# Decoder step with 32 experts: expert loop on TensorE written out, first shift and scale in two halves, 8 KB pieces for the down weights

## What was changed

Three edits together. (1) TensorE's loop of six turns is written out as Python code, so that each of the 30 experts has instructions of its own and waits on constants; the loop over the items of an expert stays, and so do the loops of the other engines. (2) The first 2048 columns of `ada_w` are reordered on the host so that each half of them holds shift and scale for half of the model width; each half is streamed, multiplied, transposed and used separately, with half of the `w_in` pieces between them; the first two `w_in` pieces go to buffers outside the ring. `cT` and `xT` (in two parts) are issued by SyncE ahead of the weights, and most constants come later. The blocks `hq0`..`hf1` are computed in two parts, rows 0 to 511 first. (3) A partition of a down piece gets rows `2p` and `2p + 1`, 8 KB in one run; the transposes of the activation take every second column to match.

```diff
-            with pe.Fori(0, (E - 2) // TURNOF) as turn:
-                _, n = nc.values_load_multi_w_load_instructions(itemtab[0:1, ds(turn * TURNOF + 2, TURNOF + 1)],
+            for p0 in range(2, E, TURNOF):
+                _, n = nc.values_load_multi_w_load_instructions(itemtab[0:1, p0:p0 + TURNOF + 1],
                                                                 engines=[mybir.EngineType.PE], min_val=0, max_val=NI - 1)
                 for x in range(TURNOF):
                     with pe.Fori(n[x], n[x + 1]) as i:
-                        item(i, 2 + x, turn)
+                        item(i, p0 + x)
```

```diff
-                    src = a["exp_w_dn"][0, ds(e, 1), k * P:(k + 2) * P, :].rearrange("a (k p) c -> p (a k) c", p=P)
+                    src = a["exp_w_dn"][0, ds(e, 1), k * P:(k + 2) * P, :].rearrange("a (p k) c -> p (a k) c", p=P)
...
-                    last = nc.tensor.transpose(banks[2][:, x * P:(x + 1) * P], actb[:, x * P:(x + 1) * P], ident)
+                    last = nc.tensor.transpose(banks[2][:, x * P:(x + 1) * P], actb.rearrange("p (f x) -> p x f", x=2)[:, x, :], ident)
```

```diff
@@ sync: order of the first transfers
-            ada(0)
-            w_in(0)
+            sp.dma_start(cT, a["cT"]).then_inc(c_landed, 16)
+            for x in range(2):
+                sp.dma_start(xT[:, 4 * x:4 * x + 4, :], a["xT"][:, 4 * x:4 * x + 4, :]).then_inc(x_landed[x], 16)
+            ada_half(0)
+            for s in range(2):
+                sp.dma_start(early_w[s], w_first(s)).then_inc(early_landed[s], 16)
+            ada_half(1)
+            for s in range(2, 4):
+                stream(w_first(s), pair(n))
+            sp.dma_start(consts[:, NFIRST:NCONST], a["consts"][:, NFIRST:NCONST]).then_inc(rest_landed, 16)
             ada(1)
@@ tensor
+            def ada_half(h):
+                b = open_turn(f"ada{'AB'[h]}")
+                for k in range(DC):
+                    if k % 2 == 0:
+                        landed(pe, slot[0])
+                    for g in range(4):
+                        last = mm(b[32 * g:32 * g + 32, 0:256], cpad[:, k, :], pair(slot[0])[:, k % 2, g * 256:(g + 1) * 256],
+                                  start=(k == 0), stop=(k == DC - 1))
...
-            ada(0, input_squares)
+            input_squares()
+            ada_half(0)
             pe.wait_ge(consts_landed, 32)
-            ada_flip(0)
...
-            group(0)
+            half_flip(0)
+            for name in first_names[:NOW]:
+                first_block(name, range(0, 4))
+            ada_half(1)
+            for name in first_names[NOW:6]:
+                first_block(name, range(0, 4))
+            half_flip(1)
+            for name in first_names[:6]:
+                first_block(name, range(4, DC))
+            for name in first_names[6:]:
+                first_block(name, range(0, DC))
@@ vector
-            step(TT(hT[:, :, :], xT[:, :, :], spread(r0), ALU.mult))
-            add_mod_bias(0)
-            dve.wait_ge(taken["v"], taken_count(TURN["adaT0"]))
-            step(gain(8, "norm1"))
-            modulate(8, 0, h_ready, True)
+            for h in range(2):
+                step(TT(hT[:, 4 * h:4 * h + 4, :], xT[:, 4 * h:4 * h + 4, :], r0.unsqueeze(1).broadcast_to([P, 4, T]), ALU.mult))
+                half_mod_bias(h)
+                step(gain(8, "norm1", 4 * h, 4 * h + 4))
+                modulate(8, 0, h_ready, 4 * h)
+            lower_bounds()
```

More of the change, by code:

```diff
@@ L71, in _constants @@
     put("ident", np.eye(P))
+    put("eps", np.full((P, 1), EPS, np.float32))
     put("before", (i[:, None] < i[None, :]).astype(np.float32))
@@ L91, in _constants @@
     put("seq9", (np.arange(NROW)[:, None] == 1 + j[None, :] // TSQ).astype(np.float32))
-    put("eps", np.full((P, 1), EPS, np.float32))
     put("head_col", np.tile((np.arange(96 + P) == 96).astype(np.float32), (P, 1)))
@@ L98 @@
 NCONST = CONSTS.shape[1]
+NFIRST = P + 1
 VEC = {"ada_b": (0, 48), "norm1": (48, 8), "norm2": (56, 8), "final": (64, 8), "lb": (72, 8),
@@ L132, in blocks @@
         return [b[0] for b in GROUPS[g][2]]
-    first = ["ss1", "ada0", "adaT0"] + blocks(0) + ["ada1"] + blocks(1) + ["adaT1", "ada2", "adaT2"]
-    out = [(n, o, (6 - (len(first) - 1 - i)) % 7) for i, (n, o) in enumerate(owned(first))]
+    out = [(n, o, bank) for (n, o), bank in zip(owned(["ss1", "adaA", "adaTA", "adaB", "adaTB"]), (7, 6, 7, 6, 7))]
+    out += [(n, o, i) for i, (n, o) in enumerate(owned(blocks(0)))]
+    first = ["ada1"] + blocks(1) + ["adaT1", "ada2", "adaT2"]
+    out += [(n, o, (6 - (len(first) - 1 - i)) % 7) for i, (n, o) in enumerate(owned(first))]
     out += [(n, o, 5 + i % 2) for i, (n, o) in enumerate(owned(sum((FILL[k] for k in FILL if k[0] < 4), [])))]
@@ L164, in slot_plan @@
     last = [g[2][-1][0] for g in GROUPS]
-    groups = ([("ada0", 8), (last[0], 4), ("ada1", 8), (last[1], 4), ("ada2", 8)] + [(n, 4) for n in last[2:]]
+    groups = ([("adaA", 4), ("adaB", 4), (last[0], 2), ("ada1", 8), (last[1], 4), ("ada2", 8)] + [(n, 4) for n in last[2:]]
               + [("bh7", 2), ("bg7", 2), ("out7", 4)])
@@ L178 @@
 NPRE = len(PLAN)
-GROUP_SLOT = [8, 20, 32, 36, 40, 44]
+GROUP_SLOT = [None, 18, 30, 34, 38, 42]
+NOW = 5
 IT_SLOTS = 12
@@ L231, in build @@
         gla = early(6 * T).rearrange("p (a u t) -> p a u t", a=3, u=2)
+        early_w = [arena[:, 6 * H * T + m * SLOT:6 * H * T + (m + 1) * SLOT].rearrange("p (k c) -> p k c", k=2) for m in range(2)]
         def late(s):
@@ L336, in build @@
         taken = {"v": sem("turn_taken_by_vector"), "s": sem("turn_taken_by_scalar")}
-        x_landed, c_landed, consts_landed, w2_landed = sem("x_landed"), sem("c_landed"), sem("consts_landed"), sem("w2_landed")
+        x_landed, early_landed = [sem("x_landed0"), sem("x_landed1")], [sem("early_landed0"), sem("early_landed1")]
+        c_landed, consts_landed, w2_landed, rest_landed = sem("c_landed"), sem("consts_landed"), sem("w2_landed"), sem("rest_landed")
         router_landed, bgu_landed, bdn_landed = sem("router_landed"), sem("bgu_landed"), sem("bdn_landed")
@@ L451, in ada, with w_first @@
                     stream(a["ada_w"][0, k * P:(k + 1) * P, i * SLOT:(i + 1) * SLOT], ring[:, n % NSLOT, :])
+            def ada_half(h):
+                for s in range(4):
+                    stream(a["ada_w"][0, 2 * s * P:(2 * s + 2) * P, h * D:(h + 1) * D].rearrange("(k p) c -> p k c", p=P), pair(n))
+            def w_first(s):
+                return a["w_in"][0, 2 * s * P:(2 * s + 2) * P, 0:D].rearrange("(k p) c -> p k c", p=P)
             def w_in(gi):
@@ L552, in _ @@
             pool.dma_start(w2[:, :], a["gla_w2"]).then_inc(w2_landed, 16)
-            pool.wait_ge(h_ready, 1)
+            wait_filled(pool, "hf3")
             load_state(0)
@@ L605, in open_turn, with ada_half, half_flip, ada @@
                 return banks[bank]
-            def ada(i, between=None):
+            def ada_half(h):
+                b = open_turn(f"ada{'AB'[h]}")
[5 more added lines that the diff above has]
+                                  start=(k == 0), stop=(k == DC - 1))
+                    if k % 2:
+                        last.then_inc(slot_used if k < DC - 1 else turn_filled, 1)
+                        slot[0] += 1
+            def half_flip(h):
+                b = open_turn(f"adaT{'AB'[h]}")
+                wait_taken(pe, TURN[f"ada{'AB'[h]}"])
+                for j in range(2):
+                    last = nc.tensor.transpose(b[:, j * P:(j + 1) * P], modsb[:, j * P:(j + 1) * P], ident)
+                last.then_inc(turn_filled, 1)
+            def ada(i):
                 b = open_turn(f"ada{i}")
                 for k in range(DC):
-                    if k == 4 and between:
-                        between()
                     landed(pe, slot[0])
@@ L629, in input_squares, with first_block @@
                 b = open_turn("ss1")
-                mm(b[:, 0:T], ones[:, :], hT[:, 0, :], start=True, stop=True).then_inc(turn_filled, 1)
+                mm(b[:, 0:T], ones[:, :], hT[:, 0, :], start=True, stop=False)
+                mm(b[:, 0:T], ones[:, :], hT[:, 1, :], start=False, stop=True).then_inc(turn_filled, 1)
+            first_names = [x[0] for x in GROUPS[0][2]]
+            def first_block(name, ks):
+                i = first_names.index(name)
+                b = open_turn(name) if ks[0] == 0 else bank_of(name)
+                for k in ks:
+                    if i == 0 and k % 2 == 0:
+                        if k < 4:
+                            pe.wait_ge(early_landed[k // 2], 16)
+                        else:
+                            landed(pe, slot[0] + k // 2 - 2)
+                        pe.wait_ge(h_ready, 1 + k // 2)
+                    w = early_w[k // 2] if k < 4 else pair(slot[0] + k // 2 - 2)
+                    ins = mm(b[:, 0:T], w[:, k % 2, i * P:(i + 1) * P], hT[:, k, :], start=(k == 0), stop=(k == DC - 1))
+                    if k == DC - 1:
+                        ins.then_inc(turn_filled, 1)
```

(89 more changed lines are left out.)

## What the kernel has to compute

```python
mod = (silu(c) @ ada_w + ada_b)                  # 1024 x 6144: six vectors per sequence
sh1, sc1, gt1, sh2, sc2, gt2 = split(mod, 6)
h = rmsnorm(x, n1) * (1.0 + sc1) + sh1
z = h @ w_in                                     # 1024 x 5648: hq, hf, hi, hg, gq, gk, gv, gr, gg, ma, mb
...                                              # two gated recurrences, merged, one output projection
x = x + gt1 * (merged @ w_out)
h2 = rmsnorm(x, n2) * (1.0 + sc2) + sh2
for e in range(32):                              # top 4 of 32, weights combine[:, e]
    gu = h2 @ w_gu[e] + b_gu[e]                  # 1024 x 2048, 8 MB
    gate, up = minimum(gu[:, :1024], 7), clip(gu[:, 1024:], -7, 7)
    act = (up + 1) * gate * sigmoid(1.702 * gate)
    out += combine[:, e] * (act @ w_dn[e] + b_dn[e])   # 1024 x 1024, 4 MB
y = rmsnorm(x + gt2 * out, final)
```

## Where the time went without the edit

| | |
|---|---|
| median of 3 runs | 1432.06 us (1426.64 to 1432.62) |
| the profiled execution: its own time, its span | 1429.85 us, 1427.9 us |
| TensorE matmul busy | 1290.9 us, 90% |
| VectorE, ScalarE busy | 510.2 us (36%), 277.7 us (19%) |
| mean granted TensorE clock | 0.932 |
| moved by DMA | 471.80 MB, mean 330 GB/s |
| instruction fetch queue q8 | 75 packets, 1.23 MB |

### Profiler output for the unedited kernel

One profiled execution on the slowest core, in us unless ns is written; L12 is line 12 of the kernel. 1 busy time (PEld: TensorE's weight loads), 2 busy tenths in 40 slices (PEclk: granted clock), 3 DMA queues, 4 the chain that ended last, 5 costly groups with the idle time before them and its releaser, 6 DMA issues.

```text
span 1427.9 us, 29503 instructions
## 1 busy us (share of the span) xinstructions
PE 1290.9 (90%) x11966; PEld 605.4 (42%) x11967; DVE 510.2 (36%) x1172; ACT 277.7 (19%) x527; POOL 22.8 (2%) x38
## 2 busy tenths in 40 slices
PE   4999999999988999979997698969999699969996
PEld 1656666666754334323332232323334234323342
DVE  3043234332374334333332132323334144333345
ACT  2130004000022122211221121111222122211222
POOL 0000000000000000000000000000000000000000
PEclk9999998979998999998998899989999899999997
DMA  9787243303449999996999999999999899996995
GB/s 388 308 333 305 61 172 121 120 17 137 144 162 368 412 417 376 393 417 283 386 416 417 417 417 417 415 416 417 417 418 416 359 409 413 412 415 275 409 412 207
DMA packets 87508, 471.80 MB, mean 330 GB/s; under 512 B 7985, under 2 KB 8001, under 8 KB 51361
## 3 DMA queue, kind: packets, MB, share of 16 engines
q1 hardware_dynamic: 84416, 460.68, 79.5%
q0 software_dynamic: 2432, 7.75, 2.0%
q10 hardware_dynamic: 576, 2.08, 0.4%
HBM read 465.63 MB, written 4.85 MB: 329 GB/s over the span
## 4 chain that ended last, share of the span: by engine, by line
PE 73%; DMA 11%; SPq 7%; issue 5%; DVE 2%; ACT 1%; DVEq 0%; ACTq 0%
PE bank L969 22%; PE bank L667 12%; PE bank L987 12%; DMA ring<-in_exp_w_dn 6%; SPq L482 6%; PE bank L939 4%; PE bank L925 4%; DMA arena<-in_exp_w_dn 3%; PE bank L806 2%; PE bank L665 2%; PE bank L946 2%; PE bank L849 2%; DMA ring<-in_ada_w 2%; PE bank L963 1%; ACT arena L1252 1%
## 5 line engine op out<-in xcount | busy, mean ns | idle before, releaser
L969 PE MATMUL bank<-ring,arena 128*32 128x512 f32 x2176 | 262.2, 631 | 7.8 <-DMA ring<-in_exp_w_gu 7.8
L1713 DVE TENSOR_SCALAR arena<-bank 128x256 f32<-128x256 f32 x56 | 23.8, 425 | 539.5 <-PE bank L969 539.5
L1707 DVE TENSOR_TENSOR gates<-gates,bank 128x1280 f32<-128x1280 f32 x112 | 166.7, 1488 | 86.7 <-PE bank L939 86.7
L667 PE MATMUL bank<-arena,ring 128*128 128x320 f32 (+1 forms) x592 | 179.1, 464 | 2.0 <-DVE arena L1327 2.0
L969 PE MATMUL bank<-arena 128*32 128x512 f32 x1408 | 163.1, 607 | 5.7 <-DMA arena<-in_exp_w_gu 5.7
L987 PE MATMUL bank<-ring,arena 128*32 128x256 f32 x2240 | 136.7, 382 | 17.9 <-ACT arena L1252 10.5
L667 PEld LDWEIGHTS bank<-arena,ring 128*128 128x128 f32 (+1 forms) x592 | 118.5, 203 | 64.2 <-issue 24.4
L969 PEld LDWEIGHTS bank<-ring,arena 128*32 128x32 f32 x2176 | 69.3, 116 | 175.6 <-issue 155.5
L1249 ACT ACTIVATE arena<-arena 128x256 f32<-128x256 f32 x56 | 23.4, 418 | 436.6 <-DVE arena L1713 436.6
L987 PEld LDWEIGHTS bank<-ring,arena 128*32 128x32 f32 x2240 | 65.8, 110 | 78.9 <-issue 25.4
L939 PE MATMUL bank<-arena 32*128 32x320 f32 x904 | 93.3, 482 | 0.7 <-issue 0.7
(11 more groups left out here) (288 smaller groups left out, 1000.3 us busy)
## 6 DMA issues: line engine op xcount, KB each, us to landing
ring<-in_exp_w_gu SPq DMA_DIRECT2D x152, 1024.0 KB, 19.2
arena<-in_exp_w_gu SPq DMA_DIRECT2D x104, 1024.0 KB, 19.4
ring<-in_exp_w_dn SPq DMA_DIRECT2D x80, 1024.0 KB, 18.6
arena<-in_exp_w_dn SPq DMA_DIRECT2D x48, 1024.0 KB, 19.2
ring<-in_ada_w SPq DMA_DIRECT2D x24, 1024.0 KB, 21.0
ring<-in_w_in SPq DMA_DIRECT2D x20, 1024.0 KB, 10.4
ring<-in_w_out SPq DMA_DIRECT2D x4, 1024.0 KB, 8.5
ring<-in_w_in SPq DMA_DIRECT2D x4, 528.0 KB, 11.1
```

Source lines behind the costliest of these rows:

```text
L667: ins = mm(b[0:w, 0:T], wts, hT[:, k, :], start=(k == 0), stop=(k == DC - 1))
L969: last = mm(out[part(g), :, :], h2g[:, chunk(k)], w[:, :, columns(g)], start=False, stop=(k == DC - 1), tile_position=(0, CAP * g))
L1707: TT(acc, acc, upper[:, :, 0:T], ALU.add).then_inc(summed, 1)
```

## Timing with the edit

| | before | after |
|---|---|---|
| median of 4 runs | 1429.65 us (1426.64 to 1432.62) | 1387.49 us (1381.67 to 1389.05) |
| span of the profiled execution | 1427.9 us | 1386.3 us |
| TensorE matmul busy | 1290.9 us | 1284.4 us |
| mean granted TensorE clock | 0.932 | 0.950 |
| DMA packets | 87508 | 72423 |

A forecast was written before the change was run, and what follows sets the result against it. With TensorE's stalls gone, the prediction took the expert stage to be bound by DMA. From 1432 us it took 9 for the start, 30 for the loop and 5 for the pieces: 1388 us, range 1370 to 1410.

The forecast's parts named there:

- each jump costs 10.7 us, and loading the counts about 2 of them: Expert stage, before L963: TensorE's 55.8 us standstill is five jumps back at 10.7 us each, loading the counts about 2.
- some 44 us of TensorE's time go and only 30 of them count: Expert stage: writing out the loop frees some 44 us of TensorE; bound by DMA, the stage returns 30 us.
- longer pieces return 5 us: Expert stage, down weights: 8 KB pieces lessen small rate dips and may return some 5 us more where DMA bounds.
- the halves gain 9 us by the end of the first blocks: Start: `hq` and `hf` begin at about 24 us, end near 62 instead of 71.09; about 9 us, moving all that follows.
- The rival: Expert stage: 25 added bodies, fetched behind queued weights at 10.7 us each, cost 214 us more, near 1600 us; slower 0.03.

## Afterwards

### Why the prediction was right

The main cause of the 42 us is the five jumps back of TensorE's outer expert loop. With the loop written out alone the kernel took 1403.38 us in place of 1428.97, 25.6 us less; TensorE's standstill at the turns fell from 55.8 to 10.3 us. The 8 KB pieces on top of it brought 9.9 us (1393.45 us), and the halves the last 6.0 us by the medians (1387.49 us), where the intervals overlap.

*That each jump costs 10.7 us, and loading the counts about 2 of them.* Right, and shown: with three turns of ten experts in place of six turns of five there were two standstills of 10.6 and 10.8 us and four of about 2, and the kernel took 1408.05 us. The read that made this safe was the first entry into the loop, which loads the same counts, jumps nowhere and had only 2.0 us.

*That some 44 us of TensorE's time go and only 30 of them count, since the stage is then bound by DMA.* The mechanism was right. 45.7 us of standstill went in the whole change, and the waits for weights grew from 24.5 to 37.8 us. The size was somewhat too large: alone, the loop gave 25.6 us. There the waits for weights took 19.5 us back, where the forecast allowed for 14. A term that the forecast had at nothing worked the other way: after each of the five jumps TensorE ran for a while at a lower clock (means of 0.69 to 0.83 over the next 9 to 10 us), which cost some 12 us in all. With the loop written out alone TensorE's busy time fell by only 3.6 us; the clock still fell in places there, after three of the six loads of the counts among them (0.72 over the next 6 us).

*That longer pieces return 5 us.* Too little: 9.9 us on top of the written-out loop. The forecast took the dips of the rate as small and did not work out what they come to. The trace of the kernel before had it: from 700 to 900 us the mean was 416 GB/s, in dips of 5 us down to 402, with 419 to 426 between most of them. With the longer pieces the mean there is 421, and over about 900 us of a stage bound by DMA that is 900 x 5 / 421, some 11 us. The same edit alone gave 2 to 3 us, at the edge of the noise; the likely reason is that TensorE, held up at the jumps for 57.2 us, still set the pace of part of the stage. The runs show a difference between pieces of 4 and 8 KB of 1.2% of the rate (416 and 421 GB/s) with a third of the bytes in the shorter pieces, and where DMA bounds 900 us that is no trifle.

*That the halves gain 9 us by the end of the first blocks, all of it kept.* Too much: 6.0 us in the whole change by the medians, 3.6 us at the end of the first blocks in the profiled execution and 1.9 us at the first bias product of the expert stage (440.8 against 442.7 us). The first blocks did start early, at 21.99 us where the forecast had 24. Two things were left out. The second half has its own way through the transposes and VectorE, and TensorE stood from 41.83 to 44.00 us for it. And the 34.8 us for the 64 products were reckoned at the full clock, while they took 39.7 us (13.89, 2.35 and 23.46), because the granted clock was at 0.50 from 22 to 26 us and from 46 to 48 us, after the two waits; the kernel before, with which the forecast compared, took 37.31 us for the same products. With the halves alone, where TensorE runs the same instructions up to there, the clock did not fall in the profiled execution, and the first blocks ended at 62.83 us, near the forecast of 62.

That the total of 1388 us was met to a microsecond is luck, by errors that cancel: 30, 5 and 9 us were forecast, and 26, 10 and 6 us measured, and the start was taken as 1432 us, 2 us above the later median. The range and the mechanism of the largest term are not luck.

*The rival, that each expert's own instructions are fetched behind queued weights at 10.7 us for each body, for a time near 1600 us.* (With 214 us more than the kernel before and 9 us off for the start, it would have been nearer 1640 us.) Refuted: in the written-out kernel 30 bodies run straight on, and the only standstills of that kind are the six loads, 10.1 us in all. Instructions that follow each other in the program were fetched without a standstill that shows, while each jump of the outer loop had one, and the kernel with the loop fetched 13 packets of 16.4 KB more (75 and 62).

### What to carry to other kernels

Look at an engine's idle time with the releaser "issue" by the single wait: here the outer loop with five experts in its body showed as five nearly equal standstills at its turns (10.6 to 10.9 us), and the first entry (2.0 us) told the price of what is loaded there from the price of the jump. Write such a loop out when its engine is near the bound, and expect back only what the next bound leaves, here 26 of 46 us. Measure the small gains after the large one: by the medians the longer pieces were worth 2 us before the loop was written out and 10 us after it, and a change made far from a loop may seem to gain because it moved the loop's code, as 33 useless matmuls gained 8.5 us here.

### What the runs showed of the hardware

- A jump back of TensorE's outer loop cost 10.7 us, the loading of the counts (2 us) included. With TensorE's later code moved by 8,448 bytes (33 tiny matmuls; the compiled program of TensorE has 431,552 bytes in place of 423,104) it cost 7.7 to 8.4 us and the time fell by 8.5 us; with the halves alone, which moved it by 8,640 bytes (431,744), 7.5 to 8.2 us. Making the jump twice as long, with its target where it was, changed nothing (10.6 and 10.8 us).
- It also depended on the traffic: 5.7 to 6.1 us with the DMA engines 23% busy, 10.7 us with them busy throughout. With the loop written out, the instruction queue q8 moved 7 or 8 packets of 16.4 KB from one load of the counts to the next, some 120 KB; with the loop it moved 10 per turn. The jumps of the inner loops over the items of one expert show no standstill: of the 56 items of the kernel before, TensorE waited with the releaser "issue" ahead of six, the first entry and the five outer jumps.
- The q8 packets are 1.23 MB / 75 = 16.4 KB each. In the whole change the 30 bodies written out run on with no standstill of this kind but those at the six loads of the counts (at most 1.8 us), and that kernel needs 13 packets fewer (62 in place of 75). How much of TensorE's code is held at a time, no run here shows.
- Why the place of the code matters is not settled, but the packets give a lead. In the kernel before, two packets had ended when TensorE went on after the jump at 633.6 us. With the code moved by the 33 matmuls, only one had ended by 641.9 us, 0.7 us before it went on, and the whole kernel needed four packets fewer (71 in place of 75). That the target lies otherwise within one of these packets of 16.4 KB is the author's guess, which no run tests; what TensorE waited for in the 5 us after that one packet is not shown.
- The granted clock after TensorE's short waits at the start (1.95 us each in the whole change) differed between executions of the same instructions (0.66 and 1.00 in the stretch of 20 to 30 us), worth 4.6 us at the end of the first blocks. After the standstills of 10.7 us the gate and up product took 8.52 to 9.81 us in place of 7.04; after the 2.0 us wait at the first entry it took 8.40 us in the kernel before and 7.05 us with the code moved.
